# Second halves of the weight units on GpSimd's queue, with a reordered opening and smaller side copies

**Trace summary.** How to read it: one execution, slowest core, us unless ns; L and a number is a source line. 1 busy time by engine, 2 the same in 40 slices (tenths; PEclk the granted TensorE clock), 3 DMA queues, 4 the chain that set the end, 5 groups by cost and what they waited for, 6 DMA issues and landing times.

```text
span 2099.9 us, 39259 instructions
## 1 busy us (share of the span) xinstructions
PE 2035.5 (97%) x15582; PEld 1970.0 (94%) x15582; DVE 1387.0 (66%) x2339; ACT 1081.4 (51%) x2151; POOL 66.1 (3%) x151
## 2 busy tenths in 40 slices
PE   4999999999999999999989999999999999999999
PEld 4999989999999999999989999999999999999999
DVE  5666857776777774448575677568667768544574
ACT  4556446555546643345455554564564466333543
POOL 1000000000001000000000100000000000000000
PEclk9999999999999999999999999999999999999999
DMA  5554564564555465554545546646645644655544
GB/s 195 188 188 136 192 214 149 162 210 154 157 197 178 131 208 185 175 176 154 163 161 173 183 128 209 211 139 192 193 143 163 218 146 137 224 180 174 166 159 148
DMA packets 118047, 365.30 MB, mean 174 GB/s; under 512 B 29864, under 2 KB 33784, under 8 KB 116424
## 3 DMA queue, kind: packets, MB, share of 16 engines
q1 hardware_dynamic: 112184, 335.74, 49.9%
q10 hardware_dynamic: 5184, 24.41, 3.1%
q0 software_dynamic: 496, 2.64, 0.3%
HBM read 334.50 MB, written 32.01 MB: 175 GB/s over the span
## 4 chain that ended last, share of the span: by engine, by line
PE 82%; DVE 7%; DMA 4%; DVEq 2%; ACT 2%; SPq 1%; issue 1%; ACTq 1%
PE main L482 25%; PE main L484 24%; PE main L483 24%; DMA raw<-wts 3%; DVE wlo L1222 1%; DVE conv_sum L1472 1%; PE yb L607 1%; PE yo L622 1%; PE yo L611 1%; DVE h_lo L1222 1%; PE t L698 1%; DVEq L1644 1%; DVEq L1348 1%; DVE y_or_x L1646 1%; ACTq L839 1%
## 5 line engine op out<-in xcount | busy, mean ns | idle before, releaser
L482 PE MATMUL main<-h_hi,whi 128*128 128x288 f32 x3888 | 1164.7, 300 | 35.4 <-DVE yssd_lo L1222 13.3
L483 PE MATMUL main<-h_lo,whi 128*128 128x288 f32 x3888 | 1149.0, 296 | 0.0
L484 PE MATMUL main<-h_hi,wlo 128*128 128x288 f32 x3888 | 1145.6, 295 | 0.0
L1222 DVE TENSOR_TENSOR wlo<-raw,whi 128x1024 fp32r<-128x1024 f32 x568 | 691.2, 1222 | 368.6 <-ACT whi L821 354.6
L482 PEld LDWEIGHTS main<-h_hi,whi 128*128 128x128 f32 x3888 | 730.7, 188 | 52.4 <-issue 18.8
L821 ACT ACTIVATE whi<-raw 128x1024 fp32r<-128x1024 f32 x568 | 577.8, 1053 | 338.3 <-DMA raw<-wts 199.6
L483 PEld LDWEIGHTS main<-h_lo,whi 128*128 128x128 f32 x3888 | 732.1, 188 | 3.4 <-issue 1.9
L484 PEld LDWEIGHTS main<-h_hi,wlo 128*128 128x128 f32 x3888 | 733.6, 189 | 0.0
L1472 DVE SCALAR_TENSOR_TENSOR conv_sum<-conv_in,gpar_sb,conv_sum 128x312 f32<-128x312 f32 x144 | 90.1, 626 | 105.3 <-ACT conv_sum L996 97.3
L482 PE MATMUL main<-yssd_hi,whi 128*128 128x288 f32 x512 | 151.8, 296 | 2.7 <-DVE yssd_lo L1222 2.7
L484 PE MATMUL main<-yssd_hi,wlo 128*128 128x288 f32 x512 | 151.6, 296 | 0.0
(11 more groups left out here) (278 smaller groups left out, 1864.1 us busy)
## 6 DMA issues: line engine op xcount, KB each, us to landing
raw<-wts SPq DMA_DIRECT2D x568, 512.0 KB, 3.7
work<-s_t SPq DMA_DIRECT2D x32, 512.0 KB, 5.4
ssm_s<-work ACTq DMA_DIRECT2D x8, 2048.0 KB, 8.3
y_or_x<-xs SPq DMA_DIRECT2D x16, 288.0 KB, 4.3
xs<-y_or_x ACTq DMA_DIRECT2D x2, 2016.0 KB, 7.8
y_or_x<-x SPq DMA_DIRECT2D x4, 576.0 KB, 6.0
xs<-y_or_x POOLq DMA_DIRECT2D x1, 2304.0 KB, 8.5
work<-kc_t SPq DMA_DIRECT2D x8, 256.0 KB, 3.8
```

The lines of the kernel that those rows point to most:

```text
L482: mm(out, w_hi, x_hi_, start=start, stop=False)
L483: mm(out, w_hi, x_lo_, start=False, stop=False)
L484: return mm(out, w_lo, x_hi_, start=False, stop=stop)
L1222: return tt(dst, raw, hi.bitcast(F32), ALU.subtract)
```

**Timings so far.**

| what | before |
|---|---|
| median of three runs | 2100.93 us |
| the profiled execution's own time | 2101.68 us |
| its span | 2099.9 us |
| TensorE matmul busy | 2035.5 us (97%) |
| VectorE busy | 1387.0 us (66%) |
| ScalarE busy | 1081.4 us (51%) |
| GpSimd busy | 66.1 us (3%) |
| TensorE busy in 0 to 28 us | 1.30 us |
| TensorE busy in 28 to 50 us | 20.17 us |
| TensorE busy in 1030 to 1075 us (the change of layers) | 35.42 us, granted clock 0.89 |
| moved by DMA | 365.30 MB, mean 174 GB/s |

**Task.**

```python
def _layer(x, p, ...):
    h = _rmsnorm(x, norm_pre)
    proj = jnp.einsum('bld,dn->bln', h, w_in)
    (z, xbc, dt_raw, q, k, v, g_att, b_sc, c_sc, h_sc, g_sc) = jnp.split(proj, _split_points(), axis=-1)
    y_ssd, ssd_buf_new, ssm_new = _ssd_branch(z, xbc, dt_raw, ...)
    y_att, k_new, v_new = _swa_branch(q, k, v, g_att, k_buf, v_buf, pos0, attn_sinks)
    y_sc, sc_buf_new = _sc_branch(b_sc, c_sc, h_sc, g_sc, sc_buf, sc_conv_w)
    mix = jnp.einsum('bln,nd->bld', jnp.concatenate([y_ssd, y_att, y_sc], axis=-1), w_out)
    x = x + _rmsnorm(mix, norm_post)
    gate = jax.nn.sigmoid(jnp.einsum('bld,de->ble', x, ple_gate).astype(jnp.float32))
    e = jnp.einsum('blp,pd->bld', p, ple_proj).astype(jnp.float32)
    x = x + (gate * e).astype(x.dtype)
    return x, ssd_buf_new, ssm_new, k_new, v_new, sc_buf_new
```

**Patch.** Of each unit SyncE now loads the first half and GpSimd the second. SyncE's small loads of a layer's parameters come ahead of the first weights, and for the second layer during the gate units; the constants are loaded in two parts, and the table of resets has a semaphore of its own. The step sizes' weights of the first layer are loaded by GpSimd, and TensorE takes their product eight blocks behind the main ones. The first two halves of weights are split before the norm. The store of the incoming x leaves the opening, and is four parts in units 14 to 17 of the first group; the copies of old keys and values are four parts in the gate units; the store of x at the end of a layer is five parts and the last two tiles. Cut to its core:

```diff
@@ -366,11 +368,11 @@
         def _(sp):
             def load_unit(u):
 
-                for h in (2 * u, 2 * u + 1):
-                    if h >= RING:
-                        sp.wait_ge(halves_used, h - RING + 1)
-                    n, c = half_source(h)
-                    sp.dma_start(RAW[h % RING][:, :], wts[n][:, c * HALF:(c + 1) * HALF]).then_inc(raw_landed[h % RING], 16)
+                h = 2 * u
+                if h >= RING:
+                    sp.wait_ge(halves_used, h - RING + 1)
+                n, c = half_source(h)
+                sp.dma_start(RAW[h % RING][:, :], wts[n][:, c * HALF:(c + 1) * HALF]).then_inc(raw_landed[h % RING], 16)
...
+            def load_layer(L):
+
+                sp.dma_start(NRM[:, 0:KT], npre[L]).then_inc(layer_in, 16)
+                sp.dma_start(DTP[0:32, 0:2], dtpar[L]).then_inc(layer_in, 16)
+                sp.dma_start(NRM[:, KT:2 * KT], npost[L]).then_inc(layer_in, 16)
+
             for j in range(4):
                 c0 = j * 4 * T
                 sp.dma_start(YX[:, c0:c0 + 4 * T], x0[:, c0:c0 + 4 * T]).then_inc(x_first[j], 16)
-            sp.dma_start(CST[:, :], consts).then_inc(const_in, 16)
+            sp.dma_start(CST[:, C_ONE:], consts[:, C_ONE:]).then_inc(const_first, 16)
+            load_layer(0)
             for L in range(0, DEPTH):
-                if L == 0:
-                    load_dt(L)
                 for k in range(3):
                     load_unit(unit(L, k))
+                    if L == 0 and k == 1:
+                        sp.dma_start(CST[:, 0:C_ONE], consts[:, 0:C_ONE]).then_inc(const_in, 16)
 
                 sp.wait_ge(x_final, L + 1)
-                sp.dma_start(NRM[:, 0:KT], npre[L]).then_inc(layer_in, 16)
-                sp.dma_start(NRM[:, KT:2 * KT], npost[L]).then_inc(layer_in, 16)
-                sp.dma_start(DTP[0:32, 0:2], dtpar[L]).then_inc(layer_in, 16)
-                sp.dma_start(RST[0:32, :], resets).then_inc(layer_in, 16)
+                sp.dma_start(RST[0:32, :], resets).then_inc(resets_in, 16)
                 load_unit(unit(L, 3))
...
-                        if g == 1 and k == 8:
-                            sp.dma_start(kold[L], kc_t[L].rearrange("g d (b w) -> (g d) b w", w=P)[:, :, NS:P]).then_inc(old_copied, 16)
-                            sp.dma_start(vold[L], vc_t[L][:, NS:P, :]).then_inc(old_copied, 16)
...
+                    if m < G:
+                        kc_m = kc_t[L, m].rearrange("d (b w) -> d b w", w=P)
+                        sp.dma_start(kold[L, m * HD:(m + 1) * HD], kc_m[:, :, NS:P]).then_inc(old_copied, 16)
+                        sp.dma_start(vold[L, m], vc_t[L, m][NS:P, :]).then_inc(old_copied, 16)
+                    if m == 4 and L + 1 < DEPTH:
+                        sp.wait_ge(x_mid, L * (KT // 2) + KT // 2)
+                        load_layer(L + 1)
...
                 pe.sem_inc(bk.free, 1)
-            wait(const_in, 16)
+            wait(const_first, 16)
             for L in range(0, DEPTH):
 
                 wait(xsq_sum, L + 1)
                 wait(T0.free, T0.in_pre(L, 0))
                 mm(T0.t[:, 0:T], ONES, SQ[:, :], start=True, stop=True).then_inc(T0.full, 1)
-                wait(dt_lo, L + 1)
                 wait(T1.free, T1.in_pre(L, 0))
                 for b in range(2):
                     wait(bank_free[b], fill(L, b, 0))
-                for n in range(KT):
-                    wait(h_lo, L * KT + (n + 1))
-                    for k in range(2):
-                        wait_half(unit(L, k), n)
-                        last = product(MAIN[k][:, 0:T], unit(L, k), n, HHI, HLO, n, n == 0, n == KT - 1)
-                        if n % 8 == 7:
-                            last.then_inc(halves_used, 1)
+                for i in range(KT + DT_LAG):
+                    if i < KT:
+                        wait(h_lo, L * KT + (i + 1))
+                        for k in range(2):
+                            wait_half(unit(L, k), i)
+                            last = product(MAIN[k][:, 0:T], unit(L, k), i, HHI, HLO, i, i == 0, i == KT - 1)
+                            if i % 8 == 7:
+                                last.then_inc(halves_used, 1)
+                    n = i - DT_LAG
+                    if n < 0:
+                        continue
+                    if n == 0:
+                        wait(dt_lo, L + 1)
                     w, wl = YHI[:, n * 32:n * 32 + P], YLO[:, n * 32:n * 32 + P]
                     c0 = n * T
                     mm(T1.t[:, 0:T], w, HHI[:, c0:c0 + T], start=(n == 0), stop=False)
                     mm(T1.t[:, 0:T], w, HLO[:, c0:c0 + T], start=False, stop=False)
                     last = mm(T1.t[:, 0:T], wl, HHI[:, c0:c0 + T], start=False, stop=(n == KT - 1))
                 last.then_inc(T1.full, 1)
+                wait(const_in, 16)
...
-                            wait(q_ready, it(L, g, 2, 1))
+                            wait(q_ready, it(L, g, 2, 0))
                             wait(att_in, it(L, g, 1) * 48)
                             scores(0)
                             scores(1)
                         if k == 3:
+                            wait(q_ready, it(L, g, 2, 1))
                             scores(2)
                             scores(3)
...
-            act.wait_ge(const_in, 16)
+            act.wait_ge(const_first, 16)
+            fn(ONE[:, :], CST[:, C_ONE:C_ONE + 1], ACT.Ln)
+            split_hi(0)
+            split_hi(1)
 
             act.sem_inc(state_stored, 16)
             act.sem_inc(s1_stored, 16)
             act.sem_inc(csout_stored, 16)
             act.sem_inc(scout_stored, 16)
             for L in range(0, DEPTH):
-                rsqrt(T0, T0.in_pre(L, 0), 1.0 / DM, C_EPS, L == 0)
+                rsqrt(T0, T0.in_pre(L, 0), 1.0 / DM, C_EPS, False)
                 if L > 0:
                     split_hi(2 * unit(L, 0) + 4)
                 for i in range(KT):
-                    if L == 0 and i in (2, 4, 6, 8, 10):
-                        split_hi(i // 2 - 1)
-                    if L == 0 and i == 2:
-                        act.wait_ge(dtw_in, 32)
+                    if L == 0 and i in (4, 6, 8):
+                        split_hi(i // 2)
+                    if L == 0 and i == 10:
+                        act.wait_ge(dtw_first, 32)
                         fn(YHI[:, 0:DTW], DTRAW[:, :], ACT.Copy).then_inc(dt_hi, 1)
                     act.wait_ge(h_scaled, L * KT + (i + 1))
                     fn(HHI[:, i * T:(i + 1) * T], HF[i % 6], ACT.Copy).then_inc(h_hi, 1)
-                act.wait_ge(layer_in, L * 64 + 64)
+                act.wait_ge(layer_in, L * 48 + 48)
...
+                    if i % 4 == 3:
+                        c0, c1 = (i - 3) * T, (i + 1) * T
+                        act.dma_start(xs[L + 1][:, c0:c1], YX[:, c0:c1]).then_inc(x_stored, 16)
...
-            dve.wait_ge(const_in, 16)
-            nc.vector.tensor_copy(SEL4[0:96, :], CST[0:96, C_SEL:C_SEL + NSM])
-            nc.vector.tensor_copy(SEL4[96:P, :], CST[96:P, C_ID + 96:C_ID + P])
+            split_lo(0)
             for L in range(0, DEPTH):
-                rsqrt(T0, L * 6 + 1, 1.0 / DM, EPS, 2 * unit(L, 0) + 3 if L else None)
-                dve.wait_ge(layer_in, L * 64 + 64)
+                rsqrt(T0, L * 6 + 1, 1.0 / DM, EPS, 2 * unit(L, 0) + 3 if L else 1)
+                dve.wait_ge(layer_in, L * 48 + 48)
                 for i in range(KT + 2):
                     if i < KT:
                         f = HF[i % 6]
                         stt(f, YX[:, i * T:(i + 1) * T], NRM[:, i:i + 1], RS[:, :], ALU.mult, ALU.mult).then_inc(h_scaled, 1)
-                    if L == 0 and i in (4, 6, 8, 10):
-                        split_lo(i // 2 - 2)
-                    if L == 0 and i == 4:
+                    if L == 0 and i in (6, 8):
+                        split_lo(i // 2 - 1)
+                    if L == 0 and i == 12:
                         dve.wait_ge(dt_hi, 1)
                         lo(YLO[:, 0:DTW], DTRAW[:, :], YHI[:, 0:DTW]).then_inc(dt_lo, 1)
...
+                if L == 0:
+                    dve.wait_ge(const_in, 16)
+                    nc.vector.tensor_copy(SEL4[0:96, :], CST[0:96, C_SEL:C_SEL + NSM])
+                    nc.vector.tensor_copy(SEL4[96:P, :], CST[96:P, C_ID + 96:C_ID + P])
...
+                    if L == 0 and g == 0:
+                        dve.wait_ge(x_slab0, 64)
...
 
+            def load_odd(u):
+
+                h = 2 * u + 1
+                if h >= NHALF:
+                    return
+                if h >= RING:
+                    pool.wait_ge(halves_used, h - RING + 1)
+                n, c = half_source(h)
+                pool.dma_start(RAW[h % RING][:, :], wts[n][:, c * HALF:(c + 1) * HALF]).then_inc(raw_landed[h % RING], 16)
+
             pool.sem_inc(conv_saved, 2)
             pool.sem_inc(sc_saved, 1)
-            pool.sem_inc(x_stored, 32)
-
-            pool.wait_ge(xsq_done, 4)
-            pool.wait_ge(raw_landed[3], 16)
```

(40 more changed lines are left out.)

**Forecast.** The opening was taken as bound by loads and VectorE's order, the rest by TensorE (97% busy). Net 6 us from the opening and 0 to 1 us from smaller copies: 2100.9 - 6.4 = 2094.5 us, range 2088 to 2104 us.

**Effect.** The kernel needs nearly the same time, 0.47% less.

The changed kernel took 2092.43 us against 2102.27 us for the kernel before, medians of runs on the same chips; the ratio is 0.9953 with a 95% interval of 0.9937 to 0.9969, so it is faster by 9.9 us (0.0047 x 2102.27), with 6.5 to 13.2 us as the interval. One of its five executions took 3307.28 us at a mean granted clock of 0.558 and is left out of the ratio.

A forecast was written before the change was run, and what follows sets the result against it.

The forecast's parts named there:

- The 4.5 us that the norm's products wait for small loads goes; TensorE starts near 23 us.: Opening: the wait behind six weight halves goes; TensorE starts near 23 in place of 28.2 us; 6.8 us gained, net 6.
- a wait for the step sizes: Opening: about 1 us of the 6.8 us gain may come back as TensorE waiting for the step sizes.
- the norm's delay: Opening: GpSimd's three halves compete with x and ScalarE splits two halves first; norm 2 us later, at about 21 us.
- The smaller copies take short bursts away: 0 to 1 us.: Steady part: smaller copies and stores remove short bursts, a gain of 0 to 1 us.
- Two queues bring nothing in the steady part.: Steady part: halves land 3.7 us after issue with six slots, units last 7.4 us; a second queue gains nothing.
- The way to a slower kernel is that GpSimd's loads land late.: All 284 units: late splits cost 0.1 us each, 28 us less the gain of 6, or 2123 us; slower: chance 0.15.
- At the change of layers nothing was to be gained.: Change of layers: the parameter loads aren't what ends the wait, so no gain there.

**Why the time came out inside the range, and which steps failed.**

The changed kernel took 2092.43 us; 2094.5 us was forecast. The total held, but because two terms that the forecast had set at nearly nothing were large and cancelled each other.

- **Main cause of the outcome.** Three parts make the 9.9 us, here by the ratios to the kernel before. The new opening with the stores in parts brings 0.55%, 11.6 us (alone it gave 2092.28 against 2102.49 us). The cache copies, in pieces and moved to the gate units, bring 0.44%, 9.2 us (with weights on one queue 2092.28 us became 2082.82 us). The second queue, which gives the change its name, takes 0.52%, 10.9 us, back (with one queue and all the rest the kernel took 2082.82 us). It is luck of the sum that the time came out 2 us from the forecast.
- **"The 4.5 us that the norm's products wait for small loads goes; TensorE starts near 23 us."** The mechanism was right in the main. The wait went, though the six weight halves ahead of the small loads, which the forecast named, were the smaller part of it: SyncE had stood 6.45 us on the load of the step sizes' weights and 3.1 us on the halves. TensorE started at 24.47 us in place of 28.18 us, without the stop of 1.64 us, which is 5.3 us where 6.8 us were forecast; of this about 1 us was to come back as a wait for the step sizes, and 0.9 us did. At 71 us the two traces differ by 4.8 us, where a net 6 us was forecast. The term that was too small is the norm's delay: forecast at 2 us, it was 3.6 us (ready at 22.38 in place of 18.81 us). GpSimd's early halves made it: the last square of x began at 13.13 us, and at 9.53 us when all weights were issued behind x. A part not forecast came beside it: the first 21 matmuls before and the first 14 after ran 0.24 us apart, later ones 0.13 us, and seven fewer slow ones are a gain of 7 x 0.11 = 0.8 us.
- **"The smaller copies take short bursts away: 0 to 1 us."** This step failed. With one queue and the copies whole, the DMA engines were 97% busy for 15 us (49% with the copies moved), ScalarE stood 13 us without weights, and TensorE then worked 3.71 of 7 us. That was in the profile of before, inside ScalarE's 199.6 us of waiting for weights: a sum over 2100 us had been read as harmless, and it held one wait of 13.05 us near 293 us, longer than the ring of splits could cover. It was not that the weights stood in line behind the copies: with the copies on the other queue the time was the same (2092.13 against 2092.28 us), and so was the hole of 13 us. The Trainium skill ("DMA: Bandwidth & Descriptors", Specifications) asks for at least 512 B for line rate; the pieces of the key copy are 124 x 4 = 496 B long, and the trace agrees that engines can be busy at little throughput (97% busy at 268 GB/s, where the opening reaches 440 GB/s). The copies also go from DRAM to DRAM, and no run here changed the length of the 496 B pieces.
- **"Two queues bring nothing in the steady part."** This step failed too. The second queue costs 11 us, and some 3 us of these are the opening. Two halves are in flight at once, and ScalarE takes halves in unit order, so what is needed first lands later: at one place the half that was needed took 6.6 us to land where one queue has 4.7 us, the next one overtook it, and 7.28 us stood between two splits in place of 5.22 us. With all halves on GpSimd's queue alone the kernel took 2086.39 us; the cost is that of having two queues, not that of GpSimd's. It is not the late opening either: that kernel starts 2.9 us late too and ends 3.9 us behind the one-queue kernel in the traces, while the changed kernel ends 12.4 us behind it. The Trainium skill ("DMA: Bandwidth & Descriptors", Queues, rings and completion order) says that each DMA engine takes turns between the queues it has work for; x landing 3.6 us later with GpSimd's halves beside it agrees with that.
- **"The way to a slower kernel is that GpSimd's loads land late."** The direction was right. With two queues and the copies left whole it did happen: 2115.11 us, slower than before. That the copies were moved kept the change from it. But it was named as an even 0.1 us in each of 284 units; the traces show a few long waits.
- **At the change of layers nothing was to be gained.** It held: TensorE's longest wait there is 6.8 us in both traces.

What stays open: how the 11 us divide. In the profiled executions, 12.4 us apart, 3.3 us are the opening, some 3 us are later waits, and 6.2 us are matmuls that ran longer, up to 5.1 us of it in three stretches at half clock; the run that was to take the opening's share out (GpSimd's first three halves issued behind x, 2093.55 us) moved the wait to another half instead. The stores in parts were not run apart from the opening, nor the copies in pieces at their old place, so neither share is known.

**What to carry to other kernels.**

Try loads that are consumed in one order on one queue first: here a second queue brought nothing, and the later half took time from the one that was needed. Move bulk copies out of the stretches that already load much, and look for them in the longest single wait, not in the sum: a consumer's 200 us of harmless waits can hide the one of 13 us that drains the ring. When a change is a bundle, undo its parts in a square of four; here a total near the forecast hid +21 and -11 us.

**What the runs showed of the hardware.**

- A transfer of 512 KB whose median is 3.9 us took 14.9 us while the key and value copies (the key copy in 496 B pieces) ran on the other queue. On the same queue as the copies it took 16.8 us (issued at 267.67 us, landed at 284.51 us), so its own queue saved it little.
- GpSimd's queue carried all 568 halves at a median of 4.1 us against 3.6 us for SyncE's. Outside the opening these two kernels' traces differ by only 1 us.
- SyncE stood 6.45 us on the second of the two loads of the step sizes' weights in the kernel before; the same two loads held GpSimd 1.23 and 0.58 us in the changed kernel.
- A wait of TensorE of 2.2 us was followed, 1 us after its end, by 3.4 us at a granted clock of 0.50. But waits of 3.16 and 1.27 us near 300 us of the kernel before were followed by none. Beside the change of layers the traces show no such stretch at 2082.82 us, two of 3.4 us with all halves on GpSimd's queue (2086.39 us), one in the kernel before (2102.27 us), three in the changed kernel (2092.43 us), and two of 10.2 us and two of 3.4 us at 2115.11 us. So the number of stretches doesn't follow the time.
